# A hybrid attention and ConvFFN layer: evictions, filter terms and the gated product in other places

### What does this kernel compute?

```python
h = rms_norm(x, norm_ffn[l])                                        # x: 512 x 1024
up = causal_dwconv(h @ w_up[l], ffn_conv_w[l], ffn_conv_b[l])       # 512 x 5632, 3 taps
gt, val = jnp.split(up, 2, axis=-1)
x = x + (jax.nn.silu(gt) * val) @ w_down[l]                         # 2816 -> 1024
# earlier in the layer
g_conv, g_attn, g_mem = jnp.split(jax.nn.sigmoid(g + b_gate[l]), 3, axis=-1)
merged = g_conv * y_conv + g_attn * y_attn + g_mem * y_mem
```

### Which lines change?

In the up projection the two older taps become one VectorE instruction of 512 columns, and their sum and the addition move to other places between the splits. The filter weights are laid out anew on the host so that one access pattern reaches them. ScalarE makes the copy of the product to its high part; GpSimd makes the product and the low part, and starts each pair of them when VectorE has finished a certain split, just ahead of the chunk's filter work. In the gate projection VectorE evicts each chunk after fewer splits, and ahead of the up projection it does fewer splits before it takes the last transposed input.

```diff
-        def tap_weights(i, tap):
-            a = PARAM_AT["ffn_taps"] + tap * 2 * FB
-            ...
+        def older_windows(i):
+            row, _, column = blocks(("up", i), T).ap
+            return bass.AP(tensor=blocks(("up", i), T).tensor, offset=blocks(("up", i), T).offset,
+                           ap=[row, [1, HALO], [T, 4], [1, OWN]])
+
+        def older_weights(i):
+            a = PARAM_AT["ffn_taps"]
+            return params[:, a:a + HALO * 2 * FB].rearrange("p (t b) -> p t b", t=HALO)[:, :, 4 * i:4 * i + 4].unsqueeze(3)\
+                .broadcast_to([P, HALO, 4, OWN])
...
TensorE
-                pe.wait_ge(act_ready, row_blocks[0] // 2 + 1)
+                pe.wait_ge(product_ready if row_blocks[0] >= WHOLE_ROWS else act_ready, row_blocks[0] // 2 + 1)
...
ScalarE
                 if i >= 3:
-                    act_.wait_ge(act_ready, i - 2)
+                    act_.wait_ge(product_ready, i - 2)
...
+            def take_product_hi(i):
+                act_.wait_ge(product_ready, i + 1)
+                first, end = 2 * i, min(2 * i + 2, WHOLE_ROWS)
+                nc.scalar.activation(act_pair[:, first:end, 0:OWN], act[:, i % 2, 0:end - first, 0:OWN], ACT.Copy)\
+                    .then_inc(product_hi, 1)
+
             for i in range(UP_CHUNKS):
+                split_past("up", i, "piece", 1, lead=4)
+                if i >= 4:
+                    take_product_hi(i - 4)
                 split_past("up", i, "piece", 1, lead=5)
...
                 if j == 0:
                     last_tap(UP_CHUNKS - 1)
-                if j == 1:
+                    take_product_hi(UP_CHUNKS - 4)
+                if j == 3:
+                    take_product_hi(UP_CHUNKS - 3)
                     silu(UP_CHUNKS - 2)
                 if j == 5:
+                    take_product_hi(UP_CHUNKS - 2)
                     silu(UP_CHUNKS - 1)
...
GpSimd
-            def gated(i):
+            def product(i):
                 pool.wait_ge(silu_ready, i + 1)
+                nc.gpsimd.tensor_tensor(act[:, i % 2, :, 0:OWN], up_t[:, i % 3, 0:2, :], up_t[:, i % 3, 2:4, :], ALU.mult)\
+                    .then_inc(product_ready, 1)
+
+            def product_lo(i):
+                pool.wait_ge(product_hi, i + 1)
...
-                then(nc.gpsimd.tensor_copy(act_pair[:, first:end, 0:OWN], made))
-                nc.gpsimd.tensor_tensor(act_pair[:, first:end, OWN:2 * OWN], made,
+                nc.gpsimd.tensor_tensor(act_pair[:, first:end, OWN:2 * OWN], act[:, i % 2, 0:end - first, 0:OWN],
                                         act_pair[:, first:end, 0:OWN].bitcast(f32), ALU.subtract).then_inc(act_ready, 1)
...
+            for i in range(2, UP_CHUNKS):
+                pool.wait_ge(lo_dve, past(("up", i, "piece", 1), 5))
+                if i >= 4:
+                    product_lo(i - 4)
+                if i >= 3:
+                    product(i - 3)
+            pool.wait_ge(lo_dve, past(("down", "piece", 1), 5))
+            product_lo(UP_CHUNKS - 4)
+            product(UP_CHUNKS - 3)
+            product_lo(UP_CHUNKS - 3)
+            product(UP_CHUNKS - 2)
+            product_lo(UP_CHUNKS - 2)
+            product(UP_CHUNKS - 1)
...
VectorE
-                split_past("gate", j, "piece", 1, lead=4)
+                split_past("gate", j, "piece", 1, lead=min(j + 1, 3))
                 take_gate(j)
...
-            split_past("up", 0, "piece", 0)
+            split_past("up", 0, "piece", 0, lead=2)
             take_gained(8)
...
-            def early_taps(i):
+            def take_older(i):
                 dve.wait_ge(tap_ready, i + 1)
-                for tap in (1, 0):
-                    ins = nc.vector.tensor_tensor(four(taps[:, i % 2 * 2 + tap, :, :]), four(blocks(("up", i), T)[:, :, tap:tap + OWN]),
-                                                  tap_weights(i, tap), ALU.mult)
-                then(ins)
-                then(nc.vector.tensor_tensor(taps[:, i % 2 * 2, :, :], taps[:, i % 2 * 2, :, :], taps[:, i % 2 * 2 + 1, :, :], ALU.add))
+                ins = nc.vector.tensor_tensor(taps[:, i % 2 * 2:i % 2 * 2 + 2, :, :], older_windows(i), older_weights(i),
+                                              ALU.mult)
+                ins.then_inc(older_ready, 1)
+
+            def sum_older(i):
+                dve.wait_ge(older_ready, i + 1)
...
             def add_taps(i):
+                dve.wait_ge(older_summed, i + 1)
...
             for i in range(UP_CHUNKS):
+                split_past("up", i, "piece", 1, lead=4)
+                if i >= 2:
+                    sum_older(i - 2)
                 split_past("up", i, "piece", 1, lead=5)
+                if i >= 2:
+                    add_taps(i - 2)
                 if i >= 1:
-                    early_taps(i - 1)
-                    add_taps(i - 1)
+                    take_older(i - 1)
             for j in range(len(DOWN)):
                 split_past("down", "piece", j, lead=5)
-
+                if j == 0:
+                    sum_older(UP_CHUNKS - 2)
                 if j == 1:
-                    early_taps(UP_CHUNKS - 1)
+                    add_taps(UP_CHUNKS - 2)
+                    take_older(UP_CHUNKS - 1)
+                if j == 2:
+                    sum_older(UP_CHUNKS - 1)
                 if j == 3:
                     add_taps(UP_CHUNKS - 1)
```

More of the change, by code:

```diff
@@ L306, in param @@
             return params[:, a:a + 1]
-        def tap_weights(i, tap):
-            a = PARAM_AT["ffn_taps"] + tap * 2 * FB
-            return params[:, a:a + 2 * FB].rearrange("p (h b) -> p h b", h=2)[:, :, 2 * i:2 * i + 2].unsqueeze(3)\
-                .broadcast_to([P, 2, 2, OWN])
+        def older_windows(i):
[6 more added lines that the diff above has]
+                .broadcast_to([P, HALO, 4, OWN])
         def stats(name, parts=P):
@@ L365, in trunk @@
         scale_ready = sem("scale_ready")
+        older_ready, older_summed = sem("older_ready"), sem("older_summed")
+        product_ready, product_hi = sem("product_ready"), sem("product_hi")
         tap_ready, silu_ready, act_ready = sem("tap_ready"), sem("silu_ready"), sem("act_ready")
@@ L885, in last_tap @@
                 if i >= 3:
-                    act_.wait_ge(act_ready, i - 2)
+                    act_.wait_ge(product_ready, i - 2)
                 for c in range(4):
-                    feature = c // 2 * FB + 2 * i + c % 2
+                    feature = 4 * i + c
                     ins = nc.scalar.activation(up_t[:, i % 3, c, :], blocks(("up", i), T)[:, c, HALO:T], ACT.Identity,
@@ L947, in then @@
                 pool.wait_ge(pool_chain, chain[0])
-            def gated(i):
+            def product(i):
                 pool.wait_ge(silu_ready, i + 1)
+                nc.gpsimd.tensor_tensor(act[:, i % 2, :, 0:OWN], up_t[:, i % 3, 0:2, :], up_t[:, i % 3, 2:4, :], ALU.mult)\
+                    .then_inc(product_ready, 1)
+            def product_lo(i):
+                pool.wait_ge(product_hi, i + 1)
                 first, end = 2 * i, min(2 * i + 2, WHOLE_ROWS)
[L952 to L957, removed]
-                then(nc.gpsimd.tensor_copy(act_pair[:, first:end, 0:OWN], made))
-                nc.gpsimd.tensor_tensor(act_pair[:, first:end, OWN:2 * OWN], made,
-                                        act_pair[:, first:end, 0:OWN].bitcast(f32), ALU.subtract).then_inc(act_ready, 1)
[L962 to L969, removed]
+                nc.gpsimd.tensor_tensor(act_pair[:, first:end, OWN:2 * OWN], act[:, i % 2, 0:end - first, 0:OWN],
+                                        act_pair[:, first:end, 0:OWN].bitcast(f32), ALU.subtract).then_inc(act_ready, 1)
+            for i in range(2, UP_CHUNKS):
[11 more added lines that the diff above has]
+            product(UP_CHUNKS - 1)
         @block.vector
@@ L1259, in _ @@
                 .then_inc(scale_ready, 1)
-            def four(t):
-                return t.rearrange("p (h b) c -> p h b c", h=2)
-            def early_taps(i):
+            def take_older(i):
                 dve.wait_ge(tap_ready, i + 1)
-                for tap in (1, 0):
-                    ins = nc.vector.tensor_tensor(four(taps[:, i % 2 * 2 + tap, :, :]), four(blocks(("up", i), T)[:, :, tap:tap + OWN]),
-                                                  tap_weights(i, tap), ALU.mult)
-                then(ins)
-                then(nc.vector.tensor_tensor(taps[:, i % 2 * 2, :, :], taps[:, i % 2 * 2, :, :], taps[:, i % 2 * 2 + 1, :, :], ALU.add))
+                ins = nc.vector.tensor_tensor(taps[:, i % 2 * 2:i % 2 * 2 + 2, :, :], older_windows(i), older_weights(i),
[3 more added lines that the diff above has]
+                dve.wait_ge(older_ready, i + 1)
+                ins = nc.vector.tensor_tensor(taps[:, i % 2 * 2, :, :], taps[:, i % 2 * 2, :, :], taps[:, i % 2 * 2 + 1, :, :],
+                                              ALU.add)
+                ins.then_inc(older_summed, 1)
             def add_taps(i):
```

(4 more changed lines are left out.)

### What does the profiler show before the change?

One profiled execution on the slowest core, in us unless ns is written; L12 is line 12 of the kernel. 1 busy time (PEld: TensorE's weight loads), 2 busy tenths in 40 slices (PEclk: granted clock), 3 DMA queues, 4 the chain that ended last, 5 costly groups with the idle time before them and its releaser, 6 DMA issues.

```text
span 253.0 us, 3008 instructions; the slowest of 8 cores (250.2 to 253.0 us)
## 1 busy us (share of the span) xinstructions
PE 233.3 (92%) x1080; PEld 145.0 (57%) x1080; DVE 207.1 (82%) x219; ACT 180.8 (71%) x254; POOL 54.0 (21%) x44
## 2 busy tenths in 40 slices
PE   0599999999999999799999999799999999997793
PEld 0335687776666467466666654266666666685550
DVE  0304969895799999999859948999999999999934
ACT  2213765948988979988588758569999999998200
POOL 0001340002012000000000000120556667777210
PEclk9999999999999999999999999999999999999999
DMA  6999999999999999979999999999999999999301
GB/s 131 270 323 329 338 326 328 335 337 333 325 348 323 335 323 341 334 260 308 302 326 326 351 333 337 316 391 313 328 345 339 351 329 343 341 310 339 126 3 41
DMA packets 12297, 76.77 MB, mean 303 GB/s; under 512 B 1422, under 2 KB 1784, under 8 KB 3834
## 3 DMA queue, kind: packets, MB, share of 16 engines
q1 hardware_dynamic: 11760, 75.44, 89.9%
q10 hardware_dynamic: 522, 1.14, 1.8%
HBM read 76.04 MB, written 0.27 MB: 302 GB/s over the span
## 4 chain that ended last, share of the span: by engine, by line
PE 45%; DVE 41%; DMA 7%; SPq 2%; issue 2%; ACT 1%; POOL 1%; ACTq 0%
DVE stage_lo L989 31%; PE bank L469 12%; PE bank L471 11%; PE bank L470 11%; DMA stage<-w_kv_dram 7%; DVE taps L1269 3%; PE bank L553 3%; PE bank L694 2%; PE bank L506 2%; DVE taps L1272 2%; DVE up_t L1275 2%; SPq L402 1%; PE bank L702 1%; POOL stat L926 1%; PE bank L703 1%
## 5 line engine op out<-in xcount | busy, mean ns | idle before, releaser
L989 DVE TENSOR_TENSOR stage_lo<-stage,w_hi 128x2048 fp32r<-128x2048 f32 (+1 forms) x65 | 146.1, 2276 | 9.2 <-ACT w_hi L724 9.0
L724 ACT ACTIVATE w_hi<-stage 128x2048 fp32r<-128x2048 f32 (+1 forms) x65 | 120.2, 1876 | 7.1 <-DMA stage<-w_mq_dram 3.0
L469 PE MATMUL bank<-w_hi,h_hi 128*66 128x512 f32 (+1 forms) x192 | 76.9, 400 | 1.4 <-DVE h_lo L1017 1.4
L470 PE MATMUL bank<-stage_lo,h_hi 128*66 128x512 f32 (+1 forms) x192 | 75.6, 394 | 0.0
L471 PE MATMUL bank<-w_hi,h_lo 128*66 128x512 f32 (+1 forms) x192 | 75.6, 394 | 0.0
L926 POOL TENSOR_TENSOR stat<-stat,neg_half 128x2 f32<-128x2 f32 (+3 forms) x7 | 11.2, 1599 | 144.2 <-DVE stat L1022 144.2
L469 PEld LDWEIGHTS bank<-w_hi,h_hi 128*66 128x66 f32 (+1 forms) x192 | 26.4, 138 | 18.0 <-DVE h_lo L1017 2.3
L471 PEld LDWEIGHTS bank<-w_hi,h_lo 128*66 128x66 f32 (+1 forms) x192 | 26.2, 137 | 18.2
L470 PEld LDWEIGHTS bank<-stage_lo,h_hi 128*66 128x66 f32 (+1 forms) x192 | 26.3, 137 | 15.3
L952 POOL TENSOR_TENSOR act<-up_t 128x128 f32<-128x128 f32 x11 | 18.9, 1715 | 33.2 <-ACT up_t L896 33.2
L742 ACT ACTIVATE tok<-bank,stat 66x512 f32<-66x512 f32 x14 | 9.6, 686 | 16.2 <-PE bank L482 8.4
(11 more groups left out here) (128 smaller groups left out, 220.7 us busy)
## 6 DMA issues: line engine op xcount, KB each, us to landing
stage<-w_up_dram SPq DMA_DIRECT2D x22, 1024.0 KB, 10.1
stage<-w_gate_dram SPq DMA_DIRECT2D x12, 1024.0 KB, 13.5
stage<-w_down_dram SPq DMA_DIRECT2D x8, 1024.0 KB, 11.9
stage<-w_conv_dram SPq DMA_DIRECT2D x6, 1024.0 KB, 28.6
stage<-w_branch_dram SPq DMA_DIRECT2D x6, 1024.0 KB, 7.0
stage<-w_o_dram SPq DMA_DIRECT2D x4, 1024.0 KB, 8.5
stage<-w_q_dram SPq DMA_DIRECT2D x4, 512.0 KB, 11.5
stage<-w_mk_dram SPq DMA_DIRECT2D x2, 1024.0 KB, 21.0
```

The lines of the kernel that those rows point to most:

```text
L469: nc.tensor.matmul(dst, x_hi, hi, start=first, stop=False)
L470: nc.tensor.matmul(dst, x_hi, lo, start=False, stop=False)
L724: nc.scalar.activation(w_hi[:, s % SPLIT_SLOTS, 0:WIDTH[PIECES[n]]], staged(n), ACT.Copy).then_inc(hi_ready, 1)
L989: nc.vector.tensor_tensor(stage_lo[:, n % STAGE_SLOTS, part], staged(n), w_hi[:, s % SPLIT_SLOTS, part].bitcast(f32), ALU.subtract).then_i ...
```

### How long did it take before?

| | |
|---|---|
| timed runs | 256.05 and 267.81 us, median 261.93 us |
| profiled execution | 254.79 us |
| its span on the slowest core | 253.0 us (cores: 250.2 to 253.0 us) |
| granted TensorE clock | 0.997 to 1.000 of full speed |
| TensorE busy | 233.3 us (92%) |
| VectorE busy | 207.1 us (82%) |
| ScalarE busy | 180.8 us (71%) |
| GpSimd busy | 54.0 us (21%) |
| DMA | 76.77 MB, mean 303 GB/s |
| chain that ended last | TensorE 45%, VectorE 41%, DMA 7% |

### What did the forecast say?

VectorE, without idle time from about 165 us, was taken as the bound; about 1.9 us from splits and some 3 us from filter work, counted as 3.5 of 5, came off 256.05 us: 252.5 us, range 249.5 to 257.0.

### Did it help?

The kernel now needs 3.6% more time.

The changed kernel is slower: the ratio of its time to the time before is 1.0355, with a 95% interval of 1.0321 to 1.0389. Its median is 264.93 us over 11 runs (263.71 at the lowest), against 261.55 us over 10 runs before (254.79 at the lowest). The forecast was 252.5 us.

A forecast was written before the change was run, and what follows sets the result against it.

The forecast's parts named there:

- only two things change VectorE's round: Up projection: of a 6.26 us round, only the two splits (about 1.9 us in all) and filter work (some 3 us) shorten.
- VectorE bounds the up projection: From about 165 us VectorE has no idle time; it is busy for 59.38 of the 60 us from 180 to 240.
- GpSimd's copy of the product slows pairs of splits from 4.48 to 4.75 us: Up projection: moving GpSimd's cast to ScalarE gives back up to 0.27 us in some seven rounds, about 1.9 us.
- The filter work falls from 1.58 to about 1.3 us a round: Up projection: one wide VectorE instruction and no waits for its own result save some 3 us over eleven rounds.
- 3.5 us will go: Whole kernel: 3.5 us counted of 5 us of VectorE savings, as GpSimd's product may still run into the next split.
- At most 4.6 us can go: TensorE's waits, 3.2 us for the down projection's last splits and 1.4 us for `h_lo`, cap the gain.
- ScalarE is nearly full and gets more: Up projection: ScalarE, busy 52.32 of 60 us, gets about 0.3 us more a round, so part of the gain stays behind.
- The strongest way to a slower kernel: Up projection: GpSimd's product misses ScalarE's gap, VectorE waits about 2 us in some eight rounds; about 264 us; over 2% slower 0.06.
- The gate evictions only move idle time: Gate projection: evicting chunks after fewer splits only moves VectorE's idle time; no gain was counted for it.

### Why was the prediction wrong?

The main cause of the slowdown is the order of two operations, not the cost of any. For each chunk of the up projection (a round) ScalarE copies two weight pieces to their high parts and VectorE subtracts for the low parts (a split of two), and both also filter. VectorE now adds the older taps of a chunk one round later, behind the round's newest split, and ScalarE's silu of that chunk, which needs the sum, kept its place. ScalarE waits for VectorE there (14.8 us in nine waits from 165 to 240 us), and VectorE then waits for ScalarE's next high part (14.2 us in nine waits). A round went from 6.26 to 7.35 us. From the first to the last chunk's older taps VectorE needed 62.2 us before (172.57 to 234.77) and 72.4 us after (171.05 to 243.49): 10.2 us more, less the 1.5 us by which it starts sooner, is the 8.7 us by which it is late at the last chunk; the whole span is 9.2 us longer. With silu alone moved one split later the same kernel was faster than before, by a ratio of 0.980. With the late addition alone, in the kernel before, the ratio was 1.042.

The step that failed is the first one after the reading of the profile: that only two things change VectorE's round, shorter splits and shorter filter work. The new place of the addition against silu stood in the sum at nothing, without a reason. It cost 1.09 us a round, where the sum had the round getting shorter.

- *VectorE bounds the up projection (59.38 of 60 us busy).* True of the kernel before. It is not true of the changed one, where no engine does: VectorE is busy for 47.35 of 60 us.
- *GpSimd's copy of the product slows pairs of splits from 4.48 to 4.75 us, and this goes away when ScalarE makes the copy.* The gain came, the reason was another. In the up rounds of the changed kernel each split takes 2.28 to 2.29 us. But it does so too with the copy put back on GpSimd beside the filter work. In the kernel before, the first split of a slow pair took 2.28 us and the second 2.55, and what was running when the second began was GpSimd's product, not the copy (below).
- *The filter work falls from 1.58 to about 1.3 us a round.* Right: 0.60 us for the wide instruction (171.05 to 171.65), 0.34 for the sum and 0.33 for the addition (until the next start), 1.27 us in all.
- *3.5 us will go.* Here the failed step reached the time. The sum took durations off each engine and kept the engines as loosely coupled as in the profile before, where ScalarE waited for VectorE's addition only three times and 6.4 us in all. But the diff turned `add_taps(i - 1)` into `add_taps(i - 2)` behind the last split of the round and left `silu(i - 2)` behind the same split.
- *At most 4.6 us can go, TensorE's waits for the last splits (3.2 us) and for `h_lo` (1.4 us).* This bound was too low by a wait that stood on the page: 1.4 us for VectorE's eviction of a gate chunk (`tok`), 6.0 us in all. With silu moved one split later 5.1 us went (a ratio of 0.980 to some 254.9 us). There TensorE's waits for VectorE and ScalarE came to 1.9 us on core 0, 4.1 us fewer; the last 1.0 us of the 5.1 is not accounted for.
- *ScalarE is nearly full and gets more.* Right once the ring is open: with silu one split later the rounds from 170 to 222 us took 5.67 to 5.87 us, and over six of them VectorE, ScalarE and TensorE were all busy almost throughout (length, then busy us of TensorE, its weight loads, VectorE, ScalarE and GpSimd, then clock, DMA share, GB/s):

```profile
187.09:222.00 34.91, 34.28 (x166) 21.12 (x165) 34.59 (x31) 34.64 (x55) 5.99 (x13) 1.00 1.00 335
```

- *The strongest way to a slower kernel is a product that misses the gap between two of ScalarE's splits, 264 us.* The time named is close to the measured one, and so was the kind of damage, VectorE waiting for a high part; that is luck, as the mechanism was not this. ScalarE waited for a product only 1.4 us in the whole changed kernel, and with the product's copy given back to GpSimd the kernel still took 263.53 us with rounds of 7.35 us. The chance of 0.06 was put on the wrong wait.
- *The gate evictions only move idle time.* Wrong as to the wait, nearly right as to the end: with the earlier evictions in the gate projection and ahead of the up projection alone, TensorE's two waits of 1.4 us were gone, but most of that was lost in the up projection, and the ratio was 0.998, 0.6 us.

What ScalarE waits for holds up the work behind it. In the trace of the changed kernel ScalarE stands idle for 1.49 us before silu in seven rounds running, and with silu one split later it starts the split in question at once, right behind its last tap (191.69 us). The Trainium skill, "PSUM — Partial Sum Buffer", section "Engine vs sequencer instructions", says that the queues of ScalarE, VectorE and GpSimd are strictly first in, first out; the trace agrees.

### What carries over to other kernels?

When an operation moves to another place on one engine, write down for each semaphore that it raises where the waiter stands on the other engine, and count the pieces that lie between; where that slack falls to nothing, the two engines can lock, as here, and no sum of durations shows it. Two engines that each wait for the other once a round, while both are far from full, were its sign in this profile: read the round as the sum of the links between them, and put the waiter one step later before anything else. Work that an engine does ahead (the splits here) should not stand in its queue behind a wait for what the other engine has just been given.

### What did the runs show of the hardware?

GpSimd's operations took several times as long beside VectorE's splits, which read two operands in SBUF, as beside its two filter products, which read one in PSUM. In the kernel before, the same copy of the product took 0.29 us beside the filter products and 2.24 us when it began beside a split:

```profile
191.29 0.29 POOL L958 CAST act_pair<-act 128x128 fp32r<-128x128 f32 x1
...
206.19 1.49 POOL L952 TENSOR_TENSOR act<-up_t 128x128 f32<-128x128 f32 x1 [1.93 <-ACT up_t L896]
207.74 2.24 POOL L958 CAST act_pair<-act 128x128 fp32r<-128x128 f32 x1
```

Which of the two engines pays depends on who comes second. In the first three rounds the product began beside the second split and took 1.84 to 2.48 us, and the splits kept 2.27 to 2.28 us each. In the seven later rounds the product began beside the first split and ended after the second had begun (here 207.27 us, the product at 207.68); that second split took 2.55 us, the 0.27 us of the slow pairs. The copy behind it then took 2.18 to 2.24 us.

In the changed kernel, beside the filter work and for the most part beside the wide instruction that reads PSUM, the product took 0.46 us (0.59 to 2.48 us before):

```profile
198.59 0.58 POOL L976 TENSOR_TENSOR act_pair<-act,act_pair 128x128 fp32r<-128x128 f32 x1 [6.35 <-DVE stage_lo L1012]
199.12 0.46 POOL L970 TENSOR_TENSOR act<-up_t 128x128 f32<-128x128 f32 x1
```

The Trainium skill, "SBUF — State Buffer", section "Who interferes with whom", has this as one port pair that VectorE and GpSimd share under an exclusive lock: a VectorE instruction with two SBUF inputs contends with a GpSimd instruction that reads SBUF, and one with at most one SBUF input, outside its two-port modes, does not. The copy's 2.24 us against 0.29 us agrees with that. The change thus moved GpSimd's work away from the splits in the up rounds (in the down projection one low part still took 2.04 us, at 244.73), and the price of the contention, 0.27 us for a pair of splits, was small beside the 1.09 us a round that the order of silu cost.
